# A third of the low-part subtractions moves from the Vector engine to the GpSimd engine

## The chip, the cores and the metric

The kernel runs on one core of a Trainium2 chip. A core has five engines that run their own instruction streams side by side and meet only in semaphores: PE (matrix products and transposes), ACT (activations and copies), DVE (elementwise work and reductions), POOL (GpSimd, elementwise work here) and SP (which only issues the loads). The metric is the time of one execution in microseconds (us). Before the change it is 2818.44 us, the median of three runs from 2817.79 to 2818.89.

## The reference, cut to what matters

Two blocks of two layers each, on 256 tokens of width 1024, all in 32-bit floats. Every layer is a feed-forward network, a mixer (three kinds of attention in block 1; a gated linear recurrence and a windowed attention in block 2), and a second feed-forward network:

```python
# block 1, per layer (rms_norm before and after each part)
x = x + 0.5 * rms_norm(swiglu(rms_norm(x, g1), wg, wu, wd), g1post)
x = x + rms_norm(hybrid_mixer(rms_norm(x, g2), ...), g2post)
x = x + 0.5 * rms_norm(swiglu(rms_norm(x, g3), wg2, wu2, wd2), g3post)
# block 2, per layer (norm before each part only)
x = x + 0.5 * swiglu_2(rmsnorm(x, n1), w_in, w_out)
x = x + merged @ w_out[l]
x = x + 0.5 * swiglu_2(rmsnorm(x, n3), w_in3, w_out3)
```

The weights are read once each, about 480 MB.

## The kernel before, in words

**Products in two parts.** PE multiplies a rounded 32-bit format. To keep precision every weight tile is split: ACT rounds `raw` to `w_high`, and another engine computes `w_low` = `raw` - `w_high`. Each product is then three products, x_high by w_high, x_high by w_low, and x_low by w_high (line 317, 24 matmuls of 512 columns for a unit).

**Units and slots.** The weights stream in units of 128 x 2048 values. A unit passes through one of three slots, 0, 1 and 2, each with its own `raw`, `w_high` and `w_low`. For a unit the order is: SP loads `raw` when the slot's last `w_low` is done (semaphore `low_done`); ACT writes `w_high` (line 298) when PE has finished the slot's last unit (`slot_used`); `w_low` follows on `high_done`; PE waits for `low_done`. In steady flow the slots take turns. In a mixer the unit numbered u+2 is split in step u, so slot 2 holds units 2, 6, 9, 12 and so on, and its splits fall in the steps 4, 7, 10, 13, ... . A mixer of block 1 has 40 units, one of block 2 has 52. In a feed-forward network slot 2 holds the first half of each up-projection; it has 11 uses there.

**Who computes w_low.** DVE does (line 303), in its program order between its other work; only the first unit in slot 1 at each of the 12 boundaries between parts is done by POOL (line 309). POOL's other work is small: powers for the norms (`rstd` line 387, `rsy` line 606, `rstd_a` line 1678, `rstd_o` line 1674), one square (line 1144), and the differences `decay` (line 1669) in the mixer of block 2.

**A boundary in block 1.** The result of a part is added to the residual in two halves of 128 tokens (tt = 0, 1). For each half: ACT sums squares (576), DVE makes `msy` (593, 594), POOL its power `rsy` (606), DVE adds to `x_res` in two instructions (601), PE transposes the new residual (333), ACT and DVE split it into `xT_high` and `xT_low` (350, 359). Then ACT's squares, DVE's `ms` (364) and POOL's `rstd` (387) close the norm. The transposes of half 1 stand in PE's queue in the middle of the products of half 0. In block 2 there is no such norm: DVE adds directly from PSUM (line 585).

**The mixer of block 2.** In steps 9 to 26 a chain of levels runs beside the projections: POOL `decay` (1669), ACT exponentials, DVE `decayed` (1500, 1501), PE (1279), DVE `hg_att` (1519). From step 22 DVE also norms and rotates the attention's queries and keys (1610, 1612, 1555 to 1561), which waits for POOL's `rstd_a`; PE transposes them (673) at the ends of units 25, 27, ... 35. At step 31 DVE writes `hg_gate` (1630), which PE transposes at the end of unit 32.

Of the kernel before, what the change touches and what calls it, by code (L numbers as in the profile page):

```python
# [37 lines left out]
SLOTS = 3  # L38
# [99 lines left out]
def build(nc, t):  # L138
    ctx = ExitStack()
    with ctx:  # L140
# [156 lines left out]
            act.wait_ge(slot_used[slot], use(blk, slot, lay, k))  # L297
            nc.scalar.activation(wh[slot][:], raw[slot][:], ACT.Copy).then_inc(high_done[slot], 1)  # L298

        def split_low(dve, blk, slot, lay, k):  # L300

            dve.wait_ge(high_done[slot], use(blk, slot, lay, k + 1 - FREE))
            nc.vector.tensor_tensor(wl[slot][:], raw[slot][:], wh[slot][:].bitcast(F32), ALU.subtract).then_inc(low_done[slot], 1)  # L303

        def split_low_lead(pool, blk, lay, k):

            slot = LEAD[1]
            pool.wait_ge(high_done[slot], use(blk, slot, lay, k + 1 - FREE))
            nc.gpsimd.tensor_tensor(wl[slot][:], raw[slot][:], wh[slot][:].bitcast(F32), ALU.subtract).then_inc(low_done[slot], 1)  # L309

        def product(pe, outs, xhi, xlo, slot, col, n, start, stop, tiles=range(TT)):

# [175 lines left out]
        def ffn_dve(dve, blk, lay, f):  # L488
            (sa, sb), sd = UP, DN
            b = [ffn_use(blk, f, s) for s in range(SLOTS)]  # L490

            def low(slot, k):
                split_low(dve, blk, slot, lay, b[slot] + k)

            def hidden(i):
                sums = acc[isinstance(i, int) and i == 0]
                dve.wait_ge(silu_done, at(lay, 22, FSTEPS * f + 1) + i)
                for tt in range(TT):
                    h = nc.vector.scalar_tensor_tensor(hid[:, tt, :], sums[tt][:, FC:2 * FC], rstd[:, tt:tt + 1],  # L499
                                                       sil[:, tt, :], ALU.mult, ALU.mult)  # L500
# [24 lines left out]
        def ffn_pool(pool, blk, lay, f):
            norm_pool(pool, lay, 2 * f)

        def ffn_sp(sp, blk, lay, f):
            gate_w, up_w, down_w, up_col = t["ffn"][blk][f]
# [454 lines left out]
        def mix1_dve(dve, lay):  # L984
# [4 lines left out]
            def table(col):  # L989
                return kblk[:, col:col + TT * 8].rearrange("p (t e) -> p t e", t=TT).unsqueeze(2).broadcast_to((P, TT, 8, 8))  # L990

            split_low(dve, 1, slot_of(2), lay, mix_use(2))
            dve.wait_ge(kblk_in, at(lay, 16, 16))
            for u in range(MIX1 + 1):

# [66 lines left out]
                if u in (14, 15):  # L1062
# [1 line left out]
                    dve.wait_ge(oTh_done, at(lay, 6, i + 1))  # L1064
                    nc.vector.scalar_tensor_tensor(oTl[0][:, 2 * i:2 * i + 2, :], wk[2][:].rearrange("p (k n) -> p k n", k=2), gdiff[:],
                                                   oTh[0][:, 2 * i:2 * i + 2, :].bitcast(F32), ALU.mult, ALU.subtract).then_inc(oTl_done, 1)
                if 0 < u < MIX1 - 1:
                    split_low(dve, 1, slot_of(u + 2), lay, mix_use(u + 2))

                h = u - DIFF0 - 1  # L1070
                if 0 <= h < NDI:
# [65 lines left out]
                                                xh[:, kt:kt + 2, :].bitcast(F32), ALU.subtract).then_inc(mTl_done, 1)  # L1137

        def mix1_pool(pool, lay):
            norm_pool(pool, lay, 1)  # L1140
            for u in range(MIX1):
                if u == 12:
                    pool.wait_ge(o_out, at(lay, 6, 2))
                    nc.gpsimd.tensor_tensor(osq[:], onat[0][:], onat[0][:], ALU.mult).then_inc(osq_done, 1)
                if u == 12:
                    pool.wait_ge(od_ms, at(lay, 1, 1))
                    nc.gpsimd.tensor_tensor(rsd[:], msd[:], neghalf[:, 0:8], ALU.pow).then_inc(od_pow, 1)
# [330 lines left out]
        def mix2_dve(dve, lay):  # L1478
# [5 lines left out]
            l2 = cols[:, C2_LB:C2_LB + 2 * HG_HEADS].rearrange("p (l h) -> p l h", l=2)  # L1484
            link(dve, nc.vector.tensor_tensor(lbm[:], l2[:, 0, :], l2[:, 1, :], ALU.max))
            nc.vector.tensor_tensor(lbe[:], l2, lbm[:].unsqueeze(1).broadcast_to((P, 2, HG_HEADS)), ALU.subtract).then_inc(lbw, 1)
            split_low(dve, 2, slot_of(2), lay, mix_use(2))
            for u in range(MIX2 + 1):

                n = u - HG0  # L1490
# [58 lines left out]
                if odd == 0 and 0 <= a < 6:  # L1549
# [9 lines left out]
                        r = nc.vector.tensor_tensor(rsq[:, tt, :].rearrange("p (h d) -> p h d", d=DH), x[:, tt, :, :], cos, ALU.mult)  # L1559
                    link(dve, r)  # L1560
                    nc.vector.tensor_tensor(stg[a % 2][:], rsq[:], rtm[:], ALU.add).then_inc(rope_done2, 1)
                if 0 < u < MIX2 - 1:
                    split_low(dve, 2, slot_of(u + 2), lay, mix_use(u + 2))
                if u == 1:

                    dve.wait_ge(lbx, at2(lay, 1, 1))
# [87 lines left out]
                                                xh[:, kt:kt + 2, :].bitcast(F32), ALU.subtract).then_inc(mTl_done2, 1)  # L1654

        def mix2_pool(pool, lay):
            norm_pool(pool, lay, 1)
            for u in range(MIX2):

                n = u + 1 - HG0  # L1660
                if 0 <= n < NHG and 0 < n % LEVELS < LEVELS - 1:
                    hf, lev = divmod(n, LEVELS)
                    L = 1 << (lev - 1)
                    g = gc[:, 4 * hf:4 * hf + 4, :].rearrange("p h (b l) -> p (h b) l", l=2 * L)
                    if lev == 1:
                        pool.wait_ge(g_done, at2(lay, 2, hf + 1))
                    if (LEVELS - 1) * hf + lev > 1:
                        pool.wait_ge(A_done, at2(lay, 2 * (LEVELS - 1), (LEVELS - 1) * hf + lev - 1))
                    nc.gpsimd.tensor_tensor(dl[:].rearrange("p h (b l) -> p (h b) l", l=2 * L), g,  # L1669
                                            g[:, :, L - 1:L].broadcast_to((P, 4 * SEQ // (2 * L), 2 * L)), ALU.subtract).then_inc(diff_ready, 1)  # L1670
                for hf, step in ((0, HG0 + LEVELS + 1), (1, HG0 + NHG + 1)):
                    if u == step:
                        pool.wait_ge(oh_ms, at2(lay, 2, hf + 1))
                        nc.gpsimd.tensor_tensor(rso[:], mso[:], neghalf[:, 0:8], ALU.pow).then_inc(oh_pow, 1)
                a, odd = divmod(u - AQ0, 2)
                if odd == 0 and 0 <= a < 6:
                    pool.wait_ge(ams_done, at2(lay, 6, a + 1))
                    nc.gpsimd.tensor_tensor(rsa[:], msa[:], neghalf[:, 0:8], ALU.pow).then_inc(apow_done, 1)  # L1678
# [88 lines left out]

        @block.vector
        def _(dve):
            for s in range(SLOTS):  # L1770
                dve.sem_inc(low_done[s], FREE)
            dve.sem_inc(x_ready, LOADED)
            norm_dve(dve, 0, 0, 0)
            for s in LEAD:
                split_low(dve, 1, s, 0, 0)
            norm_dve(dve, 0, 0, 1)
            for blk in (1, 2):
                with dve.Fori((blk - 1) * LAYERS, blk * LAYERS) as lay:
                    per = LINKS[blk]
                    chain.update(n=0, lay=lay, per=per, off=0 if blk == 1 else LAYERS * (LINKS[1] - LINKS[2]))  # L1780

                    def boundary(f):

                        for tt in range(TT):
                            post_dve(dve, blk, lay, f, tt)
                            norm_dve(dve, lay, f + 1, tt)

                    ffn_dve(dve, blk, lay, 0)
                    boundary(0)
                    t_mix[blk]["dve"](dve, lay)  # L1790
                    boundary(1)
                    ffn_dve(dve, blk, lay, 1)
                    boundary(2)
                links[blk] = chain["n"]

        @block.gpsimd
        def _(pool):
            nc.gpsimd.memset(neghalf[:], -0.5).then_inc(const_set, 1)
            pool.wait_ge(const_set, 1)
            for blk in (1, 2):  # L1800
                with pool.Fori((blk - 1) * LAYERS, blk * LAYERS) as lay:
                    ffn_pool(pool, blk, lay, 0)
                    post_pool(pool, blk, lay, 0, 0)
                    split_low_lead(pool, blk, lay, FSTEPS)
                    post_pool(pool, blk, lay, 0, 1)
                    t_mix[blk]["pool"](pool, lay)
                    post_pool(pool, blk, lay, 1, 0)
                    split_low_lead(pool, blk, lay, ffn_use(blk, 1, LEAD[1]))
                    post_pool(pool, blk, lay, 1, 1)
                    ffn_pool(pool, blk, lay, 1)  # L1810
                    post_pool(pool, blk, lay, 2, 0)
                    split_low_lead(pool, blk, lay, ffn_use(blk, 1, LEAD[1]) + FSTEPS)
                    post_pool(pool, blk, lay, 2, 1)
        assert links == LINKS, links

# [104 lines left out]
```

## Time and profile before

| | |
|---|---|
| median of three runs | 2818.44 us |
| the profiled execution, its own time | 2818.44 us |
| its span in the trace | 2816.6 us |
| PE busy | 2777.5 us (99%) |
| DVE busy | 1665.0 us (59%) |
| ACT busy | 1446.8 us (51%) |
| POOL busy | 181.4 us (6%) |
| w_low on DVE | 438 instructions, 1018.0 us |
| w_low on POOL | 12 instructions, 56.2 us |

The span runs from the first to the last recorded instruction. Busy shares are averages over the whole execution. A row of the timeline gives start, duration, engine, line, operation, output and inputs, and in brackets how long the engine was idle just before and who released it.

### The profile page before, as it was taken

The numbers are of one execution on the slowest core, as the hardware profiler recorded it, in microseconds if no ns is written. First come the engines' busy times: TensorE is split into PE (matmuls) and PEld (weight loads), VectorE is DVE, ScalarE is ACT, GpSimd is POOL, SyncE is SP. The second block draws the span as 40 slices with busy tenths as digits, with TensorE's granted clock in tenths as the row PEclk, the third lists the DMA queues.
The fourth block names the chain that finished last, engine by engine and source line by source line (L and its number), as shares of the span: only waits on it lengthen the run. The fifth ranks groups of instructions, "written<-read, shape, count | busy, mean of one in ns | idle before, by whom it ended". The sixth has DMA issues, their size and how long they took to land.

```text
span 2816.6 us, 38196 instructions
## 1 busy us (share of the span) xinstructions
PE 2777.5 (99%) x13248; PEld 2295.3 (81%) x13248; DVE 1665.0 (59%) x1961; ACT 1446.8 (51%) x2018; POOL 181.4 (6%) x89
## 2 busy tenths in 40 slices
PE   8999999999999999999999999999999999999999
PEld 6888788887887788888888888888878888888887
DVE  4556656545546656545545779555454467875555
ACT  5446455444445555544445657554444465665444
POOL 0000000000001000100000121010000012210100
PEclk9999999999999999999999999999999999999999
DMA  6555345555565444555555544446555654444553
GB/s 219 187 177 185 125 145 172 194 186 169 191 201 176 134 137 170 179 187 178 194 188 195 165 150 140 160 137 207 185 174 183 215 180 135 135 169 141 180 183 119
DMA packets 314893, 482.17 MB, mean 171 GB/s; under 512 B 15360, under 2 KB 195968, under 8 KB 314496
## 3 DMA queue, kind: packets, MB, share of 16 engines
q1 hardware_dynamic: 314752, 480.37, 51.5%
q8 instruction: 78, 1.28, 0.2%
q14 instruction: 63, 0.52, 0.1%
HBM read 479.26 MB, written 1.05 MB: 171 GB/s over the span
## 4 chain that ended last, share of the span: by engine, by line
issue 76%; PE 18%; POOL 3%; DVE 2%; ACT 0%; POOLq 0%; DVEq 0%; ACTq 0%
PE bank L317 15%; PE bank L1279 1%; POOL w_low L309 1%; DVE w_low L303 1%; POOL rstd L387 1%; POOL rstd_a L1678 1%; DVE hg_att L1519 0%; PE bank L333 0%; PE bank L1274 0%; PE bank L673 0%; ACT xT_high L350 0%; ACT squares L353 0%; DVE decayed L1501 0%; DVE stage L1612 0%; DVE rope_sq L1559 0%
## 5 line engine op out<-in xcount | busy, mean ns | idle before, releaser
L303 DVE TENSOR_TENSOR w_low<-raw,w_high 128x2048 fp32r<-128x2048 f32 x438 | 1018.0, 2327 | 574.1 <-ACT w_high L298 567.5
L298 ACT ACTIVATE w_high<-raw 128x2048 fp32r<-128x2048 f32 x451 | 861.4, 1914 | 559.7 <-PE bank L317 556.6
L317 PE MATMUL bank<-w_high,xT_high 128*128 128x512 f32 x2688 | 1066.0, 397 | 18.0 <-DVE w_low L303 12.7
L317 PE MATMUL bank<-w_high,xT_low 128*128 128x512 f32 x2688 | 1049.5, 390 | 0.0
L317 PE MATMUL bank<-w_low,xT_high 128*128 128x512 f32 x2688 | 1048.6, 390 | 0.0
L317 PEld LDWEIGHTS bank<-w_high,xT_high 128*128 128x128 f32 x2688 | 505.8, 188 | 136.8 <-issue 21.2
L317 PEld LDWEIGHTS bank<-w_high,xT_low 128*128 128x128 f32 x2688 | 505.5, 188 | 108.1
L317 PEld LDWEIGHTS bank<-w_low,xT_high 128*128 128x128 f32 x2688 | 506.2, 188 | 101.0
L460 ACT ACTIVATE silu<-bank,rstd 128x256 f32<-128x256 f32 x176 | 73.8, 471 | 288.5 <-PE bank L317 288.5
L317 PE MATMUL bank<-w_high,hT_high 128*128 128x512 f32 x640 | 206.4, 404 | 0.0
L317 PE MATMUL bank<-w_high,hT_low 128*128 128x512 f32 x640 | 199.2, 392 | 0.0
L317 PE MATMUL bank<-w_low,hT_high 128*128 128x512 f32 x640 | 198.6, 392 | 0.0
L468 ACT ACTIVATE hT_high<-bank 128x256 fp32r<-128x256 f32 x160 | 60.6, 384 | 228.0 <-PE bank L317 171.5
L499 DVE SCALAR_TENSOR_TENSOR hidden<-bank,rstd,silu 128x256 f32<-128x256 f32 x176 | 77.1, 480 | 166.9 <-ACT silu L460 166.9
L317 PEld LDWEIGHTS bank<-w_low,hT_high 128*128 128x128 f32 x640 | 120.1, 188 | 27.6
L317 PEld LDWEIGHTS bank<-w_high,hT_low 128*128 128x128 f32 x640 | 120.2, 188 | 26.5
L317 PEld LDWEIGHTS bank<-w_high,hT_high 128*128 128x128 f32 x640 | 114.3, 189 | 19.0
L309 POOL TENSOR_TENSOR w_low<-raw,w_high 128x2048 fp32r<-128x2048 f32 x12 | 56.2, 4685 | 954.2 <-ACT w_high L298 954.2
L506 DVE TENSOR_TENSOR hT_low<-bank,hT_high 128x256 fp32r<-128x256 f32 x160 | 66.7, 421 | 80.3 <-ACT hT_high L468 80.3
L606 POOL TENSOR_TENSOR rsy<-msy,neghalf 128x1 f32<-128x1 f32 x12 | 6.6, 547 | 1067.3 <-DVE msy L594 1067.3
L1669 POOL TENSOR_TENSOR decay<-log_decay 128x1024 f32<-128x1024 f32 x28 | 58.1, 2073 | 243.4 <-DVE decayed L1501 172.3
L359 DVE SCALAR_TENSOR_TENSOR xT_low<-bank,cols,xT_high 128x128 fp32r<-128x128 f32 x128 | 34.6, 344 | 41.8 <-ACT xT_high L350 41.8
(249 smaller groups left out, 2274.8 us busy)
## 6 DMA issues: line engine op xcount, KB each, us to landing
raw<-in_w_in SPq DMA_DIRECT2D x288, 512.0 KB, 4.4
raw<-in_ffn_w_in SPq DMA_DIRECT2D x176, 512.0 KB, 4.5
raw<-in_ffn_wg SPq DMA_DIRECT2D x88, 512.0 KB, 3.9
raw<-in_ffn_wu SPq DMA_DIRECT2D x88, 512.0 KB, 4.9
raw<-in_ffn_wd SPq DMA_DIRECT2D x88, 512.0 KB, 4.1
raw<-in_ffn_w_out SPq DMA_DIRECT2D x88, 512.0 KB, 4.2
raw<-in_w_out SPq DMA_DIRECT2D x32, 512.0 KB, 4.0
raw<-in_w_branch_a SPq DMA_DIRECT2D x16, 512.0 KB, 3.9
```

What stands on the lines that cost most here:

```text
L298: nc.scalar.activation(wh[slot][:], raw[slot][:], ACT.Copy).then_inc(high_done[slot], 1)
L303: nc.vector.tensor_tensor(wl[slot][:], raw[slot][:], wh[slot][:].bitcast(F32), ALU.subtract).then_inc(low_done[slot], 1)
L309: nc.gpsimd.tensor_tensor(wl[slot][:], raw[slot][:], wh[slot][:].bitcast(F32), ALU.subtract).then_inc(low_done[slot], 1)
L317: mm = pe.matmul(o[:, 0:n], x[:, rows], w[slot][:, col + j * n:col + (j + 1) * n], start=start and first, stop=stop and last)
L359: nc.vector.scalar_tensor_tensor(xl[:, kt, tt * P:(tt + 1) * P], wk[2 * tt + kt // 4][:, (kt % 4) * P:(kt % 4 + 1) * P], gain(n, kt), xh[: ...
L387: nc.gpsimd.tensor_tensor(rstd[:], ms[:], neghalf[:, 0:TT], ALU.pow).then_inc(rstd_done, 1)
L460: a = nc.scalar.activation(sil[:, tt, :], sums[tt][:, 0:FC], ACT.Silu, scale=rstd[:, tt:tt + 1])
L468: nc.scalar.activation(dst[:, k, :], ps[2 + k][:, 0:SEQ], ACT.Copy).then_inc(hTh_done, 1)
L499: h = nc.vector.scalar_tensor_tensor(hid[:, tt, :], sums[tt][:, FC:2 * FC], rstd[:, tt:tt + 1], sil[:, tt, :], ALU.mult, ALU.mult)
L506: nc.vector.tensor_tensor(dst[:, k, :], ps[2 + k][:, 0:SEQ], high[:, k, :].bitcast(F32), ALU.subtract).then_inc(hTl_done, 1)
L1279: mm = pe.matmul(late[0], Av[:, h, cs], late[1], start=True, stop=True)
L1669: nc.gpsimd.tensor_tensor(dl[:].rearrange("p h (b l) -> p (h b) l", l=2 * L), g, g[:, :, L - 1:L].broadcast_to((P, 4 * SEQ // (2 * L), 2 * ...
```

## The change

All uses of slot 2 (`POOLS = 2`) have their `w_low` computed by POOL instead of DVE: 11 in each feed-forward network, 13 in a mixer of block 1 and 17 in one of block 2, 148 in all. The operation, its tiles and its semaphores are the same; `split_low` now takes the engine. In POOL's stream the new instruction stands ahead of the power of the norm (`rstd`) at the start of each part, in a loop in the feed-forward networks, and in the mixers in the same step as it had on DVE, ahead of that step's `rstd_o` and `rstd_a` and behind its `decay`.

```diff
+POOLS = 2
...
-        def split_low(dve, blk, slot, lay, k):
-
-            dve.wait_ge(high_done[slot], use(blk, slot, lay, k + 1 - FREE))
-            nc.vector.tensor_tensor(wl[slot][:], raw[slot][:], wh[slot][:].bitcast(F32), ALU.subtract).then_inc(low_done[slot], 1)
-
-        def split_low_lead(pool, blk, lay, k):
-
-            slot = LEAD[1]
-            pool.wait_ge(high_done[slot], use(blk, slot, lay, k + 1 - FREE))
-            nc.gpsimd.tensor_tensor(wl[slot][:], raw[slot][:], wh[slot][:].bitcast(F32), ALU.subtract).then_inc(low_done[slot], 1)
+        def split_low(eng, ops, blk, slot, lay, k):
+
+            eng.wait_ge(high_done[slot], use(blk, slot, lay, k + 1 - FREE))
+            ops.tensor_tensor(wl[slot][:], raw[slot][:], wh[slot][:].bitcast(F32), ALU.subtract).then_inc(low_done[slot], 1)
...
             def low(slot, k):
-                split_low(dve, blk, slot, lay, b[slot] + k)
+                if slot != POOLS:
+                    split_low(dve, nc.vector, blk, slot, lay, b[slot] + k)
...
         def ffn_pool(pool, blk, lay, f):
+            split_low(pool, nc.gpsimd, blk, POOLS, lay, ffn_use(blk, f, POOLS))
             norm_pool(pool, lay, 2 * f)
+            with pool.Fori(0, FSTEPS - 1) as i:
+                split_low(pool, nc.gpsimd, blk, POOLS, lay, ffn_use(blk, f, POOLS) + 1 + i)
...
-                if 0 < u < MIX1 - 1:
-                    split_low(dve, 1, slot_of(u + 2), lay, mix_use(u + 2))
+                if u < MIX1 - 1 and slot_of(u + 2) != POOLS:
+                    split_low(dve, nc.vector, 1, slot_of(u + 2), lay, mix_use(u + 2))
...
         def mix1_pool(pool, lay):
+            split_low(pool, nc.gpsimd, 1, POOLS, lay, mix_use(2))
             norm_pool(pool, lay, 1)
...
+                if 0 < u < MIX1 - 1 and slot_of(u + 2) == POOLS:
+                    split_low(pool, nc.gpsimd, 1, POOLS, lay, mix_use(u + 2))
...
         def mix2_pool(pool, lay):
+            split_low(pool, nc.gpsimd, 2, POOLS, lay, mix_use(2))
             norm_pool(pool, lay, 1)
...
+                if 0 < u < MIX2 - 1 and slot_of(u + 2) == POOLS:
+                    split_low(pool, nc.gpsimd, 2, POOLS, lay, mix_use(u + 2))
```

The mixer of block 2 has the same edit on DVE as that of block 1, and the start-up counts of `low_done` move with their slots.

POOL's stream at the boundary from the mixer of block 1 to the second feed-forward network, before (the digit behind a tile's name is its slot):

```order
L606 TENSOR_TENSOR rsy<-msy,neghalf 128x1
L308 REGISTER_ALU
L309 TENSOR_TENSOR w_low1<-raw1,w_high1 128x2048
L605 REGISTER_ALU
L606 TENSOR_TENSOR rsy<-msy,neghalf 128x1
L386 REGISTER_ALU
L387 TENSOR_TENSOR rstd<-ms,neghalf 128x2
```

and after:

```order
L605 TENSOR_TENSOR rsy<-msy,neghalf 128x1
L303 REGISTER_ALU
L304 TENSOR_TENSOR w_low1<-raw1,w_high1 128x2048
L604 REGISTER_ALU
L605 TENSOR_TENSOR rsy<-msy,neghalf 128x1
L303 REGISTER_ALU
L304 TENSOR_TENSOR w_low2<-raw2,w_high2 128x2048
L381 REGISTER_ALU
L382 TENSOR_TENSOR rstd<-ms,neghalf 128x2
```

A subtraction for slot 2 now stands directly behind the second `rsy` and ahead of `rstd`; before, DVE had it behind `ms`.

DVE's stream in step 31 of the mixer of block 2, before (`hg_v` is PSUM times a small tile, `stage` the attention's keys, `hg_gate` the gate):

```order
L1602 TENSOR_SCALAR ms_a<-ss_a 128x8
L1621 TENSOR_TENSOR hg_v<-bank,rstd_o 128x2x2x128 x2
L303 TENSOR_TENSOR w_low<-raw,w_high 128x2048
L1610 TENSOR_TENSOR stage_0_107<-stage_0_107,rstd_a 128x1024
L619 REGISTER_ALU
L1612 TENSOR_TENSOR stage_0_107<-stage_0_107,cols 128x1024
L619 REGISTER_ALU
L1630 TENSOR_TENSOR hg_gate<-hg_gate,hg_v 128x2x512 x2
```

and after:

```order
L1602 TENSOR_SCALAR ms_a<-ss_a 128x8
L1621 TENSOR_TENSOR hg_v<-bank,rstd_o 128x2x2x128 x2
L1610 TENSOR_TENSOR stage_0_107<-stage_0_107,rstd_a 128x1024
L618 REGISTER_ALU
L1612 TENSOR_TENSOR stage_0_107<-stage_0_107,cols 128x1024
L618 REGISTER_ALU
L1630 TENSOR_TENSOR hg_gate<-hg_gate,hg_v 128x2x512 x2
```

The subtraction ahead of the keys' norm is gone from DVE; on POOL it stands behind the `rstd_a` for which line 1610 waits.

## Rows read from the trace of the kernel before

**Rows 1.** The page's first part: busy us, share of the span, instructions.
```profile
PE 2777.5 (99%) x13248; PEld 2295.3 (81%) x13248; DVE 1665.0 (59%) x1961; ACT 1446.8 (51%) x2018; POOL 181.4 (6%) x89
```

**Rows 2.** Waits of PE: waiting, releaser; us in total, times, longest us.
```profile
PE bank L317 <- DVE w_low L303: 12.7, 3, 7.8
...
PE bank L1312 <- ACT exp_att L1459: 3.6, 4, 1.4
...
PE bank L673 <- DVE o_diff L1123: 2.3, 2, 1.1
...
PE bank L782 <- DVE w_diff L1081: 1.0, 2, 0.5
```

**Rows 3.** Groups of instructions: busy us, mean ns, idle before and releaser.
```profile
L303 DVE TENSOR_TENSOR w_low<-raw,w_high 128x2048 fp32r<-128x2048 f32 x438 | 1018.0, 2327 | 574.1 <-ACT w_high L298 567.5
...
L309 POOL TENSOR_TENSOR w_low<-raw,w_high 128x2048 fp32r<-128x2048 f32 x12 | 56.2, 4685 | 954.2 <-ACT w_high L298 954.2
```

**Rows 4.** Timeline of the first feed-forward loop, DVE and PE.
```profile
37.49 2.29 DVE L303 TENSOR_TENSOR w_low<-raw,w_high 128x2048 fp32r<-128x2048 f32 x1 [0.47 <-ACT w_high L298]
...
43.02 0.60 PE L418 MATMUL bank<-konst,hidden 128*128 128x128 f32 x4
```

**Rows 5.** Timeline of the boundary at 478 to 489 us, DVE, then POOL.
```profile
478.39 0.15 DVE L593 TENSOR_TENSOR msy<-ssy 128x1 f32<-128x1 f32 x1
...
482.75 2.16 DVE L359 SCALAR_TENSOR_TENSOR xT_low<-bank,cols,xT_high 128x128 fp32r<-128x128 f32 x8 [1.94 <-ACT xT_high L350]
...
485.42 1.00 DVE L593 TENSOR_TENSOR msy<-ssy 128x1 f32<-128x1 f32 x1
...
487.28 1.42 DVE L601 SCALAR_TENSOR_TENSOR x_res<-post,rsy,x_res 128x512 f32<-128x512 f32 x2
...
481.77 4.64 POOL L309 TENSOR_TENSOR w_low<-raw,w_high 128x2048 fp32r<-128x2048 f32 x1 [2.41 <-ACT w_high L298]
486.69 0.55 POOL L606 TENSOR_TENSOR rsy<-msy,neghalf 128x1 f32<-128x1 f32 x1 [0.29 <-DVE msy L594]
```

**Rows 6.** Timeline around 1678 and 1697 us, mixer of block 2, DVE, then POOL.
```profile
1697.17 0.69 DVE L1500 TENSOR_TENSOR decayed<-decay,hqT 128x512 f32<-128x512 f32 x1
1697.77 0.69 DVE L1501 TENSOR_TENSOR decayed<-decay,hkT 128x512 f32<-128x512 f32 x1
...
1678.27 1.64 POOL L1678 TENSOR_TENSOR rstd_a<-ms_a,neghalf 128x8 f32<-128x8 f32 x1 [2.31 <-DVE ms_a L1602]
...
1697.34 2.01 POOL L1678 TENSOR_TENSOR rstd_a<-ms_a,neghalf 128x8 f32<-128x8 f32 x1 [6.12 <-DVE ms_a L1602]
```

**Rows 7.** Timeline of the boundary at 206 us, ACT, DVE, PE's weight loads.
```profile
206.49 1.98 ACT L298 ACTIVATE w_high<-raw 128x2048 fp32r<-128x2048 f32 x1
...
208.51 1.42 DVE L601 SCALAR_TENSOR_TENSOR x_res<-post,rsy,x_res 128x512 f32<-128x512 f32 x2
...
209.98 0.42 PEld L333 LDWEIGHTS bank<-konst,x_res 128*128 128x128 f32 x4 [0.24 <-DVE x_res L601]
```

**Rows 8.** PE at 674 us; then stretches: us, PE busy (count), granted clock, DMA.
```profile
674.36 0.49 PE L317 MATMUL bank<-w_high,xT_high 128*128 128x512 f32 x1 [1.88 <-DVE xT_low L359]
...
674.00:680.00 6.00, 5.64 (x18) 0.72 0.55 178
688.00:696.00 8.00, 5.47 (x24) 1.00 0.50 155
```

**Rows 9.** Timeline of DVE at the turn of the layer loop.
```profile
688.33 2.29 DVE L303 TENSOR_TENSOR w_low<-raw,w_high 128x2048 fp32r<-128x2048 f32 x1 [3.06 <-issue]
```

**Rows 10.** Timeline of the mixer of block 2, steps 28 to 35, DVE and PE.
```profile
1727.18 0.17 DVE L1602 TENSOR_SCALAR ms_a<-ss_a 128x8 f32<-128x8 f32 x1 [2.54 <-ACT o_sq L1427]
...
1747.94 1.09 PE L673 MATMUL bank<-konst,hg_gate 128*128 128x128 f32 x8 [0.68 <-DVE hg_gate L1630]
...
1764.02 1.22 DVE L1561 TENSOR_TENSOR stage<-rope_sq,rope_tm 128x1024 f32<-128x1024 f32 x1
...
1767.06 1.03 PE L673 MATMUL bank<-konst,stage 128*128 128x128 f32 x8
```

More of the change, by code:

```diff
@@ L990, in table @@
                 return kblk[:, col:col + TT * 8].rearrange("p (t e) -> p t e", t=TT).unsqueeze(2).broadcast_to((P, TT, 8, 8))
-            split_low(dve, 1, slot_of(2), lay, mix_use(2))
             dve.wait_ge(kblk_in, at(lay, 16, 16))
@@ L1486, in mix2_dve @@
             nc.vector.tensor_tensor(lbe[:], l2, lbm[:].unsqueeze(1).broadcast_to((P, 2, HG_HEADS)), ALU.subtract).then_inc(lbw, 1)
-            split_low(dve, 2, slot_of(2), lay, mix_use(2))
             for u in range(MIX2 + 1):
@@ L1561, in mix2_dve @@
                     nc.vector.tensor_tensor(stg[a % 2][:], rsq[:], rtm[:], ALU.add).then_inc(rope_done2, 1)
-                if 0 < u < MIX2 - 1:
-                    split_low(dve, 2, slot_of(u + 2), lay, mix_use(u + 2))
+                if u < MIX2 - 1 and slot_of(u + 2) != POOLS:
+                    split_low(dve, nc.vector, 2, slot_of(u + 2), lay, mix_use(u + 2))
                 if u == 1:
@@ L1769, in _ @@
         def _(dve):
-            for s in range(SLOTS):
+            for s in (0, 1):
                 dve.sem_inc(low_done[s], FREE)
@@ L1774, in _ @@
             for s in LEAD:
-                split_low(dve, 1, s, 0, 0)
+                split_low(dve, nc.vector, 1, s, 0, 0)
             norm_dve(dve, 0, 0, 1)
@@ L1798, in _ @@
             nc.gpsimd.memset(neghalf[:], -0.5).then_inc(const_set, 1)
+            pool.sem_inc(low_done[POOLS], FREE)
             pool.wait_ge(const_set, 1)
@@ L1803, in _ @@
                     post_pool(pool, blk, lay, 0, 0)
-                    split_low_lead(pool, blk, lay, FSTEPS)
+                    split_low(pool, nc.gpsimd, blk, LEAD[1], lay, FSTEPS)
                     post_pool(pool, blk, lay, 0, 1)
@@ L1807, in _ @@
                     post_pool(pool, blk, lay, 1, 0)
-                    split_low_lead(pool, blk, lay, ffn_use(blk, 1, LEAD[1]))
+                    split_low(pool, nc.gpsimd, blk, LEAD[1], lay, ffn_use(blk, 1, LEAD[1]))
                     post_pool(pool, blk, lay, 1, 1)
@@ L1811, in _ @@
                     post_pool(pool, blk, lay, 2, 0)
-                    split_low_lead(pool, blk, lay, ffn_use(blk, 1, LEAD[1]) + FSTEPS)
+                    split_low(pool, nc.gpsimd, blk, LEAD[1], lay, ffn_use(blk, 1, LEAD[1]) + FSTEPS)
                     post_pool(pool, blk, lay, 2, 1)
```

## The prediction

> **What bounds the kernel now.** Start with the page's busy shares: PE is busy for 2777.5 of 2816.6 us [rows 1], so nothing off PE's path can gain more than the 39 us in which it is idle, and what stalls PE is paid in full. Then the waits of PE [rows 2]: only a few of them are for DVE's work, and w_low has three, 12.7 us, the longest of 7.8 at the start where the first load ends late; that one stays. Then the groups [rows 3]: a w_low takes 2.33 us on DVE and 4.69 on POOL. DVE sat waiting for w_high ahead of its w_low, 567.5 us in all, so DVE is not late on average. Last the timelines of the places where DVE is late or where POOL meets it [rows 4 to 10]. Those decide.
>
> **What moves.** 148 subtractions leave DVE (148 x 2.33 = 344 us) and go to POOL (148 x 4.69 = 693 us, which takes it from 181 to some 875 us, 31% of the span). Neither engine is the bound. What counts is where the longer instruction is waited for, and what it keeps out.
>
> **Steady flow costs nothing.** In a feed-forward loop slot 2's subtraction starts at 37.49. On POOL it would end near 42.2, while PE is still ahead of the transposes at 43.02 that stand inside the unit before the next use of slot 2 [rows 4]. The load that follows is issued 2.4 us later; a slot's turn is three units long, and SP serves the slots in turn, so this stays hidden. Without that cover each of the 80 loop turns would cost up to 2.4 us; I leave that out of the range.
>
> **The port.** At 485.42 DVE's msy, a sum of two single numbers, takes 1.00 us where the same line at 478.39 takes 0.15; it ends at 486.42, when POOL's w_low ends (481.77 + 4.64 = 486.41) [rows 5]. Both its inputs are in SBUF. The eight xT_low at 482.75, with one input in PSUM, ran beside the same POOL instruction in 2.16 us, unhindered. So a DVE instruction with two SBUF inputs stands still until POOL's is over.
>
> The Trainium skill, in "SBUF — State Buffer", section "Who interferes with whom", says the same as a rule: the port pair is an exclusive lock for a whole instruction, and issue order decides who waits. A model of shared bandwidth would charge each such meeting a fraction; the row above goes with the lock, and so does my sum.
>
> Who gets it between two DVE instructions that follow on each other? At 1697.34 POOL's rstd_a came up while line 1500 was running with line 1501 right behind. It took 2.01 us, against 1.64 at 1678.27 where nothing ran beside it at its start; the 0.37 more end with line 1500 at about 1697.8, and had it waited for line 1501 too it would be about 1.0 [rows 6]. So POOL slips in between. This rests on one pattern, seen once in each layer, with a short reader.
>
> **Boundaries of block 1.** The second rsy ends at 487.24 and the two halves of x_res start at 487.28 (two SBUF inputs, 1.42 us for both) [rows 5]. After the change slot 2's subtraction stands directly behind this rsy, and its w_high is ready by then. At 206 us w_high ends at 208.47 and the first x_res starts at 208.51 [rows 7]: POOL comes up some 0.05 us later and takes the port ahead of the second. PE waits for that very x_res already: 0.24 us at 209.98 [rows 7], so there is no slack. Each such meeting holds x_res, and with it the transposes and PE, for 4.64 less the 0.1 or so by which the reads end before the instruction: 4.5 us. There are six such boundaries (two layers, three parts). Five should collide. The sixth is the turn of the layer loop, where DVE needed 3.06 us to issue its next instruction [rows 9]; if POOL's turn takes over 1.4 us, x_res is through. Bounds for one boundary: 0 (POOL late) to 4.7. Taken: 5 x 4.5 = 22.5 us, near the upper end because behind a mixer [rows 5] POOL has nothing left to wait for when rsy ends. Block 2 adds x_res from PSUM, one SBUF input: nothing.
>
> **The clock.** Behind a gap of 1.88 us at 674.36 the granted clock averaged 0.72 over 674 to 680, so a part of it at the lower of its two levels (1.2 instead of 2.4 GHz). Behind the gap of about 2.5 us at 688 it stayed at 1.00 [rows 8]. One fall costs 6 x 0.28 = 1.7 us. I take 1.6 for each of the five new gaps of 4.5 us, 8.0 us; bounds 0 and 11 (with the gaps of the mixers).
>
> **Mixer of block 2.** From 1697 to 1772 DVE runs almost without a pause, mostly on rotations and norms whose inputs are both in SBUF. There a subtraction on POOL keeps DVE out for 4.69 and spares it 2.33: DVE loses 2.36. The slot 2 steps are 22, 25, 28, 31 and 34: 5 x 2.36 = 11.8 us. Against it stand the 2.54 us in which DVE was idle at 1727.18, and the end: line 1561 ended at 1765.24 and PE used it at 1767.06, 1.8 us of slack. At hg_gate there is none, PE waited 0.68 us there (1747.94) [rows 10]. 11.8 - 2.5 - 1.8 = 7.5 us for a layer, 15.0 for two. Bounds: 0, if rstd_a and the rotations happen to miss POOL's stretches, and 11.8 x 2 = 23.6. The levels in steps 10 to 21 are delayed too, by under 1 us as the steps lie, and no wait of PE for them stands in its list: nothing, or 2 us at most.
>
> **Mixer of block 1.** In step 7 PE waits 0.5 us for w_diff [rows 2]; the subtraction on POOL ends about where line 1078 wants to read, and adds about 1 us: 2.0 for two layers, bounds -1.0 (that wait gone) and 9.
>
> **What goes.** At the two turns of the layer loop PE waits for slot 2's w_low, which DVE issues late [rows 9]: 12.7 - 7.8 = 4.9 us [rows 2]. On POOL it is ready 5 us earlier; what comes next, DVE's hidden, is not waited for by PE in the half unit that follows. PE's waits for o_diff (2.3 us, w_low stood ahead of it in step 13) and the larger of the exp_att waits (2 x 1.4, step 37) go as well [rows 2]. Sum 4.9 + 2.3 + 2.8 = 10.0 us; bounds 0 and 11.
>
> **Sum**, on the profiled execution, whose own time of 2818.44 is also the median: 22.5 + 8.0 + 15.0 + 2.0 - 10.0 = 37.5 us more, 2856 us.
>
> **The rivals.**
> 1. POOL does not slip in between two DVE instructions, so a meeting hurts only where POOL comes first. For: rows 6 show it once, with a short reader; at 206 us DVE is ahead by 0.05 us. Against: the 0.37 us. Then only the two boundaries after a mixer collide: 2 x 6.1 + 15.0 + 2.0 - 10.0 = +19, 2838 us.
> 2. More of it: the sixth boundary collides too (+6.1) and four large gaps of the second mixers bring the clock down (+6.4): +50, 2868 us. For: no slack anywhere on PE. Against: the turn of the loop.
> 3. The other side: POOL's start behind rsy takes longer than the 0.8 us that the first x_res needs, so x_res is always through, and the relief of DVE in the mixers outweighs the lock. Then only the 10.0 us of waits go: 2808 us. It decides at POOL's gap between rsy and w_low: under 0.1 us I expect, above 0.8 us this rival is right. For: no row shows POOL with a ready instruction of this size behind a power. Against: rsy itself starts 0.28 us behind a w_low, with DVE's msy still to be finished in between [rows 5].
> 4. The change moves work and PE does not notice, losses and gains within 5 us of each other: 2818 us. Against: rows 5.
>
> **How the numbers follow.** Main case 0.50 (2856, its own range 2845 to 2866), rival 1 0.25, rival 2 0.12, rival 3 0.08, rival 4 0.05. The range from 2828 to 2874 holds the first three with their bounds and leaves out the last two. A change under 0.2% (5.6 us) can't be told from none here: faster 0.08, same 0.05, slower 0.87.
>
> **What would show it.** Right: at five boundaries of block 1 an x_res of some 5 us beside a POOL w_low, PE waits for x_res of line 601 rising from 1.8 us to over 20, granted clock below 1 behind them; in the second mixer waits of PE for hg_gate and stage of 3 us; no wait for w_low at the turns of the loop. Wrong: x_res at 0.75 us each, or the POOL w_low starting over 0.8 us behind rsy; PE waits for POOL's w_low in the loops, which would mean that steady flow was not covered.

## The result and the profile after

The changed kernel takes 2865.68 us (median of four runs, 2865.07 to 2867.71) against 2818.66 (the kernel before, now a median of four): 1.0164 times the kernel before, with an interval from 1.0151 to 1.0175. It is slower by 47 us. The forecast was 2856, so it named the side and held the time in its range, and was 10 us short. The profiled execution went from a span of 2816.6 to one of 2862.9 us, 46.3 more.

The page's first part, which answers [rows 1]:

```profile
PE 2791.3 (98%) x13248; PEld 2306.4 (81%) x13248; DVE 1437.7 (50%) x1813; ACT 1446.7 (51%) x2018; POOL 854.8 (30%) x237
```

DVE lost 227 us of work and not the 344 that the subtractions take alone, because its record of a blocked instruction counts the standstill as busy. POOL rose to 854.8 us. PE's idle time went from 39 to 72 us, and PE's busy time rose by 13.8, nearly all of it matmuls at the lower clock (13.3 in the table below).

PE's waits (us in total, times, longest us), which answer [rows 2]:

```profile
PE bank L328 <- DVE x_res L600: 25.4, 10, 4.3
PE bank L312 <- DVE w_low L304: 7.8, 1, 7.8
PE bank L672 <- DVE hg_gate L1630: 7.1, 2, 3.6
PE bank L1280 <- DVE hg_att L1519: 6.3, 4, 1.7
...
PE bank L781 <- DVE w_diff L1079: 3.2, 2, 1.6
...
PE bank L672 <- DVE stage L1561: 2.5, 1, 2.5
...
PE bank L312 <- POOL w_low L304: 2.0, 6, 0.4
PE bank L1269 <- DVE hg_att L1519: 1.8, 2, 0.9
PE bank L1313 <- ACT exp_att L1460: 0.7, 2, 0.3
```

Four kinds of wait are new or have grown: x_res, hg_gate and stage, hg_att, and w_diff. Only 7.8 us of waiting for w_low are left, the start. o_diff is gone from the list. The wait for POOL's own w_low stayed at 2.0 us: POOL, with an instruction twice as long, was never late. It was in the way.

One boundary, at 208 us, which answers [rows 5, 7]; the timeline's columns are start, us, engine and line. DVE's first x_res, then POOL, then PE:

```profile
208.13 5.09 DVE L600 SCALAR_TENSOR_TENSOR x_res<-post,rsy,x_res 128x512 f32<-128x512 f32 x1
...
207.54 0.55 POOL L605 TENSOR_TENSOR rsy<-msy,neghalf 128x1 f32<-128x1 f32 x1 [0.29 <-DVE msy L593]
208.15 4.52 POOL L304 TENSOR_TENSOR w_low<-raw,w_high 128x2048 fp32r<-128x2048 f32 x1
...
213.27 1.87 PE L328 MATMUL bank<-konst,x_res 128*128 128x128 f32 x8 [4.24 <-DVE x_res L600]
```

x_res took 0.75 us before and takes 5.09 now, until POOL's subtraction ends at 212.67 and half a microsecond of its own work is done. PE stands for 4.24 us.

The turn of the layer loop, which answers [rows 9], again DVE, POOL, PE:

```profile
687.83 0.75 DVE L600 SCALAR_TENSOR_TENSOR x_res<-post,rsy,x_res 128x512 f32<-128x512 f32 x1
688.49 5.05 DVE L600 SCALAR_TENSOR_TENSOR x_res<-post,rsy,x_res 128x512 f32<-128x512 f32 x1
...
687.92 5.08 POOL L304 TENSOR_TENSOR w_low<-raw,w_high 128x2048 fp32r<-128x2048 f32 x1
...
693.60 0.66 PE L328 MATMUL bank<-konst,x_res 128*128 128x128 f32 x4 [2.38 <-DVE x_res L600]
```

POOL came up 0.67 us behind the start of rsy instead of 0.61, so the first x_res had already begun. POOL got the port between the two, and the second x_res stood still. PE had been held for 1.7 us at 686 already, so it arrived later and waited 2.38.

Granted clock (stretch, us, PE busy with its count, clock, DMA, GB/s), which answers [rows 8]:

```profile
212.00:218.00 6.00, 4.73 (x18) 0.72 0.42 159
496.00:504.00 8.00, 6.28 (x20) 0.57 0.42 136
...
1806.00:1812.00 6.00, 4.77 (x18) 0.72 0.20 56
2530.00:2538.00 8.00, 5.52 (x17) 0.57 0.40 131
```

Behind each of the six boundaries, and at two places in the block-2 mixers, a stretch ran partly at the lower level, 1.2 GHz (a mean clock of 0.57 or 0.72 in all eight). The dip that the kernel before had at 674 [rows 8] is gone; at the same place, now 686, the clock is full:

```profile
686.00:692.00 6.00, 4.84 (x22) 1.00 0.51 178
```

Both programs issue the same 13248 matmuls in the same order, so each can be held against its twin. How far PE lags behind the kernel before is then a curve, and each place where it climbs is one term of the sum:

| term | forecast | measured |
|---|---|---|
| PE held by x_res, five boundaries | 22.5 | 21.5 (4.3, 4.2, 4.3, 4.2, 4.4) |
| the sixth, turn of the loop | 0 | 2.5 |
| lower clock at boundaries, less the dip that went | 8.0 | 9.1 (10.8 less 1.7) |
| block-2 mixers, dense stretch | 15.0 | 13.8 |
| block-2 mixers, steps 10 to 21 | 0 (2 at most) | 4.6 |
| lower clock in the block-2 mixers | 0 | 4.2 |
| w_diff | 2.0 | 2.2 |
| waits that go: turns, exp_att, o_diff | -10.0 | -11.0 |
| the start and small drifts | 0 | -0.6 |
| sum | 37.5 | 46.3 |

A step of the curve is a little larger than the wait that the list shows at the same place: 1.3 us for each o_diff that the list has at 1.1. The expectations of experiments 1 to 3 use somewhat different sizes (23.3 for x_res at six boundaries, 8.2 for the clock there, 4.9 for the turns, 18.6 and 3.9 for the mixers, where the curve has 24.0, 9.1, 5.2, 18.4 and 4.2); no choice between their rivals hangs on that.

The clock terms belong to these two traces and don't simply add. In experiments 1 and 2 below, where the boundaries no longer hold PE, the same waits in the block-2 mixers bring lower clock at other and more places, 9.2 and 5.9 us in place of 4.2. The dip at 674 is there in the trace of experiment 2 and missing in those of 1, 8 and 9.

Two victims in the mixer of block 2, in DVE's, POOL's and PE's timelines, first ahead of the dense stretch, then in it, where [rows 6, 10] are from:

```profile
1657.83 5.10 DVE L1501 TENSOR_TENSOR decayed<-decay,hkT 128x512 f32<-128x512 f32 x1
...
1657.54 4.84 POOL L304 TENSOR_TENSOR w_low<-raw,w_high 128x2048 fp32r<-128x2048 f32 x1 [4.26 <-ACT w_high L299]
...
1664.41 1.77 PE L1280 MATMUL bank<-decayed 128*128 128x64 f32 x14 [1.70 <-DVE hg_att L1519]
...
1777.26 5.63 DVE L1610 TENSOR_TENSOR stage<-stage,rstd_a 128x1024 f32<-128x1024 f32 x1 [0.56 <-POOL rstd_a L1681]
...
1775.59 1.64 POOL L1681 TENSOR_TENSOR rstd_a<-ms_a,neghalf 128x8 f32<-128x8 f32 x1 [10.18 <-DVE ms_a L1602]
1777.19 4.62 POOL L304 TENSOR_TENSOR w_low<-raw,w_high 128x2048 fp32r<-128x2048 f32 x1
```

The second victim has the boundary's pattern: POOL delivers a small power that DVE waits for, and takes the port with its own next instruction 0.07 us ahead of the DVE instruction that this power releases.

### The profile page after: what moved, and what is told of

Same layout as the page of the kernel before. It is cut to its first block, busy times and chain, and to the rows that moved or that the text cites. A ratio compares the mean times of both kernels' runs of the same rounds, so it can differ in the third digit from the quotient of the medians.

```text
span 2862.9 us, 38428 instructions
## 1 busy us (share of the span) xinstructions
PE 2791.3 (98%) x13248; PEld 2306.4 (81%) x13248; DVE 1437.7 (50%) x1813; ACT 1446.7 (51%) x2018; POOL 854.8 (30%) x237
## 4 chain that ended last, share of the span: by engine, by line
issue 66%; PE 20%; POOL 10%; DVE 3%; ACT 1%; POOLq 0%; DVEq 0%; ACTq 0%
PE bank L312 17%; POOL w_low L304 9%; PE bank L1280 1%; DVE decayed L1501 1%; DVE hg_att L1519 1%; DVE stage L1610 0%; DVE w_low L304 0%; PE bank L672 0%; DVE x_res L600 0%; POOLq L524 0%; POOL rstd_a L1681 0%; ACT w_high L299 0%; PE bank L328 0%; PE bank L1275 0%; DVE decayed L1500 0%
## 5 line engine op out<-in xcount | busy, mean ns | idle before, releaser
L304 POOL TENSOR_TENSOR w_low<-raw,w_high 128x2048 fp32r<-128x2048 f32 x160 | 742.7, 4643 | 1664.6 <-ACT w_high L299 1664.2
L304 DVE TENSOR_TENSOR w_low<-raw,w_high 128x2048 fp32r<-128x2048 f32 x290 | 676.3, 2335 | 347.3 <-ACT w_high L299 346.9
L328 PE MATMUL bank<-konst,x_res 128*128 128x128 f32 x208 | 33.6, 308 | 32.4 <-DVE x_res L600 25.4
L1280 PEld LDWEIGHTS bank<-decayed 128*128 128x128 f32 x448 | 53.8, 191 | 10.7 <-issue 9.0
```

The costliest lines, as they stand in the source:

```text
L304: ops.tensor_tensor(wl[slot][:], raw[slot][:], wh[slot][:].bitcast(F32), ALU.subtract).then_inc(low_done[slot], 1)
L328: tr = pe.transpose(wk[2 * tt + kt // 4][:, (kt % 4) * P:(kt % 4 + 1) * P], X[:, tt, kt * P:(kt + 1) * P], ident)
L1280: mm = pe.matmul(late[0], Av[:, h, cs], late[1], start=True, stop=True)
```

## The experiments

All of them are edits of the changed kernel unless said otherwise. Times are medians; the ratios are to the kernel before on the same chip, with 95% intervals.

**1. The first subtraction of each part back on DVE**

```diff
-                if slot != POOLS:
+                if slot != POOLS or (isinstance(k, int) and k == 0):
@@ ffn_pool, mix1_pool, mix2_pool
-            split_low(pool, nc.gpsimd, ..., POOLS, lay, ...)
@@ mix1_dve, mix2_dve
+            split_low(dve, nc.vector, ..., POOLS, lay, mix_use(2))
```

> The changed kernel with one part undone: the first slot-2 subtraction of each part (12 in the program) is back on DVE, where it stood before; the other slot-2 subtractions (FFN loops and mixers) stay on POOL. Port theory: the changed kernel's PE waits for x_res go (23.3 us more than before, at six boundaries) and with them the low granted clock behind them (8.2 us net); the w_low waits at the two turns of the layer loop come back (4.9 us). 2865.7 - 23.3 - 8.2 + 4.9 = 2839. Rival, load theory: POOL's work costs by its amount (shared bandwidth), so 12 of 160 instructions give back 12/160 of 47 us, 3.5 us: 2862.

Measured: 2840.84 us, ratio 1.0073 (1.0057 to 1.0088). PE's waits for x_res fall back to 1.8 us, and its waits for w_low are the old ones again:

```profile
PE bank L312 <- DVE w_low L304: 12.7, 3, 8.0
```

Twelve of POOL's 160 subtractions carry 25 of the 47 us, and that is net of the 5 us at the turns that came back. The amount of work on POOL doesn't explain that; the place does.

**2. The same work on POOL, but behind x_res**

```diff
@@ ffn_pool (the mixers alike, with 1 for 2 * f)
+            pool.wait_ge(x_ready, at(lay, 12, LOADED + 4 * 2 * f))
             split_low(pool, nc.gpsimd, blk, POOLS, lay, ffn_use(blk, f, POOLS))
```

> The changed kernel with one added wait: POOL's first slot-2 subtraction of each part starts only when the last x_res of the boundary is done; the amount of work on POOL is the same. Port theory: the x_res stand still no longer, -23.3 us and -8.2 us of clock; the subtraction then runs beside xT_low, which reads PSUM, and ends 4.7 us behind x_res, while PE wants it 6.2 us behind, so the turns' 4.9 us stay gone: 2865.7 - 31.5 = 2834. Load theory: nothing changes, 2866. If the subtraction is too late instead, PE waits for POOL's w_low show it, up to 12 x 4 us.

Measured: 2834.87 us, ratio 1.0048 (1.0032 to 1.0063). The boundary at 208 us, DVE, then POOL:

```profile
208.27 1.42 DVE L601 SCALAR_TENSOR_TENSOR x_res<-post,rsy,x_res 128x512 f32<-128x512 f32 x2
210.95 2.16 DVE L354 SCALAR_TENSOR_TENSOR xT_low<-bank,cols,xT_high 128x128 fp32r<-128x128 f32 x8 [1.26 <-ACT xT_high L345]
...
209.85 4.63 POOL L304 TENSOR_TENSOR w_low<-raw,w_high 128x2048 fp32r<-128x2048 f32 x1 [1.61 <-DVE x_res L601]
```

Delaying the subtraction by 1.7 us brings back 31 us (33 by the two ratios). Both x_res are short again, and the eight xT_low, which read PSUM, run beside POOL in the same 2.16 us as ever. With the loops' and mixers' subtractions untouched, the boundary's share is settled.

**3. Block-2 mixers back on DVE, all but step 37**

```diff
@@ mix2_dve
-                if u < MIX2 - 1 and slot_of(u + 2) != POOLS:
+                if u < MIX2 - 1 and (slot_of(u + 2) != POOLS or u and u not in (37,)):
@@ mix2_pool
-                if 0 < u < MIX2 - 1 and slot_of(u + 2) == POOLS:
+                if u in (37,):
```

> The changed kernel with the slot-2 subtractions of the block-2 mixers back on DVE, all but the one of step 37 (15 of 17 a layer; the first of the part stays on POOL as well). My accounting of the two traces gives those steps 18.6 us of PE waits (hg_att 9.6, hg_gate and stage 9.0) and 3.9 us of low clock: 2865.7 - 22.5 = 2843. Forecast as recorded gave them 15.0 and no clock: 2851. Load theory: 30 of 160 instructions, 9 us: 2857.

Measured: 2843.09 us, ratio 1.0079 (1.0063 to 1.0094), 22.6 us under the changed kernel. hg_att and stage are gone from PE's waits, hg_gate is back at what it was, and at the place of the dip at 2530 the clock is full (first the stretch, then the wait):

```profile
2512.00:2520.00 8.00, 7.31 (x38) 1.00 0.29 111
```

```profile
PE bank L672 <- DVE hg_gate L1630: 1.4, 2, 0.7
```

So the mixers of block 2 cost 22.6 us (24 by the two ratios), not the 15.0 of the forecast.

**4. POOL's subtraction in four pieces**

```diff
+            width = 512 if ops is nc.gpsimd else 2048
+            for c in range(0, 2048, width):
+                low = ops.tensor_tensor(wl[slot][:, c:c + width], raw[slot][:, c:c + width],
+                                        wh[slot][:, c:c + width].bitcast(F32), ALU.subtract)
+            low.then_inc(low_done[slot], 1)
```

> The changed kernel with every POOL subtraction in four instructions of 512 columns, one behind the other. Lock for one instruction, with the port passed on between two: a blocked DVE instruction waits for a quarter, some 1.2 us, and two x_res at a boundary for up to two quarters; 1.2 to 2.4 instead of 4.0 at six boundaries, half or less of the mixers' 18.6 us, and less low clock: 2830 to 2845. Shared bandwidth, or POOL keeping the port from piece to piece: no change, 2866, or a little more for the fixed cost of 480 more instructions on POOL.

Measured: 2847.12 us (2840.43 to 2850.2), ratio 1.0096 (1.0079 to 1.0113). DVE, POOL and PE at the boundary at 209 us:

```profile
209.02 3.44 DVE L604 SCALAR_TENSOR_TENSOR x_res<-post,rsy,x_res 128x512 f32<-128x512 f32 x2
...
208.96 5.90 POOL L306 TENSOR_TENSOR w_low<-raw,w_high 128x512 fp32r<-128x512 f32 x4
...
210.84 0.66 PE L332 MATMUL bank<-konst,x_res 128*128 128x128 f32 x4 [0.91 <-DVE x_res L604]
212.52 0.66 PE L332 MATMUL bank<-konst,x_res 128*128 128x128 f32 x4 [1.01 <-DVE x_res L604]
```

The port changes hands between two instructions: each x_res waits for one piece and no more, PE 1.9 us instead of 4.2. Shared bandwidth, and POOL keeping the port from piece to piece, are both out. The gain is 18.6 us and just short of the forecast: a quarter takes 1.34 us, not 1.16, PE's waits for POOL's w_low rise from 2.0 to 4.9, and in the mixers PE's waits for hg_att, hg_gate and stage are still 11.4 us. Perhaps many DVE instructions in a row each meet a piece there; that isn't shown.

**5. A small instruction ahead of the first subtraction**

```diff
+        spare = sb("spare", [P, 1])
@@ ffn_pool, mix1_pool, mix2_pool, ahead of the first split_low
+            nc.gpsimd.tensor_tensor(spare[:], neghalf[:, 0:1], neghalf[:, 1:2], ALU.mult)
```

> The changed kernel with one POOL instruction on a 128x1 tile (some 0.5 us) ahead of the first slot-2 subtraction of each part, its result unused. The first x_res then has the port before POOL comes up. If POOL slips in between two DVE instructions that follow on each other, the second x_res (and not the first) takes 5 us at every boundary and PE waits 2.4 us as at the turn of the loop, instead of 4.2, at five boundaries: -9 us, 2857, and -0 to -6 of clock. If POOL gets the port only when DVE pauses (rival 1 as recorded), both x_res take 0.75 us and 31.5 us go: 2834.

Measured: 2874.86 us, ratio 1.0199 (1.0183 to 1.0214): 9 us slower than the changed kernel, which neither theory had. Two things had to be taken apart, so the tile was moved behind the arena, where it shifts nothing.

> The tiny-instruction run again, its 4-byte result now behind the arena, so that no other tile moves. Placement theory: the 9 us are gone. What stays is the question the run was made for: the second x_res stands still for 5 us instead of the first; PE needs both halves ahead of its next matmuls and waits 4.25 us for the second where it waited 4.2 for the first, so the time is that of the changed kernel, 2866. Rival (the instruction itself costs): 2875.

Measured: 2864.16 us, ratio 1.0158 (1.0142 to 1.0174). The 9 us were not the instruction's. DVE, POOL and PE at the first boundary of this run:

```profile
207.09 5.66 DVE L602 SCALAR_TENSOR_TENSOR x_res<-post,rsy,x_res 128x512 f32<-128x512 f32 x2
...
207.02 0.19 POOL L1140 TENSOR_TENSOR spare<-neghalf 128x1 f32<-128x1 f32 x1
207.16 5.04 POOL L305 TENSOR_TENSOR w_low<-raw,w_high 128x2048 fp32r<-128x2048 f32 x1
...
212.80 0.47 PE L329 MATMUL bank<-konst,x_res 128*128 128x128 f32 x1 [4.25 <-DVE x_res L602]
```

POOL comes up while the first x_res is running, waits for it (5.04 instead of 4.52 us) and takes the port ahead of the second, though that one follows directly. The pair takes the same 5.7 us, and PE, which needs both halves, waits just as long. Rival 1 of the prediction (POOL gets in only where DVE pauses) is refuted. The expectation for the first of these runs had read the turn's 2.38 us as the price of a blocked second half; it was PE's own delay there that shortened the wait.

**6. Where the 9 us came from: an unused tile of 32 bytes**

```diff
         neghalf = sb("neghalf", [P, 16])
+        pad = sb("pad", [P, 8])
```

> The changed kernel and an unused tile of 32 bytes a partition ahead of the arena (the region with hT, oT, the mixers' tiles), with no added instruction. The run with the tiny instruction was 9.2 us slower than the changed kernel, and its trace has the steps of matmuls fed from hT at 231.9 to 233.2 ns instead of about 229 to 230.5, while those fed from xT, which lies ahead of the added tile, keep 227. Placement theory: the shift alone does it, 2865.7 + 9 = 2875. Rival: the tiny instruction or POOL's start does it: 2866.

Measured: 2875.14 us, ratio 1.0193 (1.0177 to 1.0208). The shift alone does it. Then the other way, 64 bytes (`[P, 16]`) in the kernel before:

> The kernel before and an unused tile of 64 bytes a partition ahead of the arena, which brings its start from 64 past a multiple of 128 bytes to 0. In the kernel before the steps of the matmuls fed from hT are 229.0, 230.1 and 230.6 ns on average, against 227.2 to 227.6 for those fed from xT, whose tile starts on a multiple of 128. Placement theory: hT's steps fall to 227.5, 640 x (1.5 + 2.6 + 3.1) ns = 4.6 us, and the mixers' arena tiles give about 1 more: 2818.7 - 5.5 = 2813. Rival (only multiples of 64 matter): no change, 2819.

Measured: 2815.18 us, ratio 0.9980 (0.9971 to 0.9989), 4.5 us less. Matmuls fed from hT (busy us, mean ns), in the kernel before, where the arena starts 64 bytes past a multiple of 128:

```profile
L317 PE MATMUL bank<-w_high,hT_low 128*128 128x512 f32 x640 | 199.2, 392 | 0.0
L317 PE MATMUL bank<-w_low,hT_high 128*128 128x512 f32 x640 | 198.6, 392 | 0.0
```

in the changed kernel with 32 bytes added (96 past):

```profile
L313 PE MATMUL bank<-w_low,hT_high 128*128 128x512 f32 x640 | 201.0, 395 | 0.0
L313 PE MATMUL bank<-w_high,hT_low 128*128 128x512 f32 x640 | 200.4, 394 | 0.0
```

and in the kernel before with 64 added (0 past):

```profile
L318 PE MATMUL bank<-w_low,hT_high 128*128 128x512 f32 x640 | 198.3, 391 | 0.0
L318 PE MATMUL bank<-w_high,hT_low 128*128 128x512 f32 x640 | 197.7, 390 | 0.0
```

These durations overlap; the step from one matmul's start to the next's, where the price is paid, was for w_high with hT_low 230.1, 232.0 and 228.0 ns, for w_high with hT_high 230.6, 232.7 and 228.2, but for w_low with hT_high 229.0, 233.1 and 228.9: there the 64 bytes changed nothing. 640 of each make 5 of the 9.5 us and 3 of the 4.5; the rest lies elsewhere, in the mixers' tiles or in dips of the clock, and wasn't separated. The operand that moved is the stationary one, which PE loads from hT. What in the load makes the difference the runs don't show.

**7. The small instruction again, with a copy in place of the subtraction**

```diff
@@ ffn_pool, mix1_pool, mix2_pool: the first subtraction, behind the small instruction
-            split_low(pool, nc.gpsimd, blk, POOLS, ...)
+            nc.gpsimd.tensor_copy(wl[slot][:], raw[slot][:]).then_inc(low_done[slot], 1)
```

> Control for the tiny-instruction run: the same program, but the first slot-2 w_low of each part is on POOL a copy of raw (one SBUF input) instead of raw minus w_high (two), so those units' low parts are not the reference's. If any POOL instruction on SBUF holds the port: the second x_res stands still for as long as the copy takes, 2857 less what the copy is shorter. If only two-input POOL instructions hold it: both x_res 0.75 us at all six boundaries, 2834.

Measured: 2850.83 us, ratio 1.0111 (1.0096 to 1.0127); its twin is the 2874.86 of experiment 5, with the same placement (there the small instruction stands ahead of POOL's wait for w_high, here behind it). This kernel leaves out the subtraction in those units, so its output isn't the reference's. DVE, then POOL:

```profile
208.51 3.07 DVE L607 SCALAR_TENSOR_TENSOR x_res<-post,rsy,x_res 128x512 f32<-128x512 f32 x2
...
208.68 2.36 POOL L311 CAST w_low<-raw 128x2048 fp32r<-128x2048 f32 x1
```

A POOL instruction with a single SBUF input holds the port as well: the pair of x_res takes 3.07 us instead of 1.42. The wait follows the length of POOL's instruction: PE's longest wait for x_res is 1.6 us beside 2.36 us of POOL, and 4.3 beside 5.04 in the twin (both records hold POOL's own wait for the first x_res).

**8. Only the loops on POOL**

The first subtractions as in experiment 1; in both mixers the set of steps on POOL is empty, as in experiment 3.

> Only the slot-2 subtractions of the FFN loops are on POOL (88 instructions); the first of each part and all of the mixers are on DVE as before. Forecast as recorded, steady flow costs nothing: 2818.7, within 0.1% of the kernel before, and no PE wait for POOL's w_low. Load theory: 88/160 of 47 = 26 us more: 2845. Port theory with a victim in the loop (hidden and hT_low read PSUM, so none expected): each meeting that PE notices would show 80-fold.

The loops have 80 such instructions, not the 88 written there. Measured: 2823.21 us, ratio 1.0015 (1.0006 to 1.0024). PE has no new wait in any loop, so steady flow is free. But the time isn't quite that of the kernel before. PE's lag climbs at one place, the turn of the loop in block 2: 2.2 us of waiting, where DVE issued its first subtraction late, and 2.3 us of lower clock behind it. Against that the dip at 674 of the kernel before isn't there, 1.9 us less. DVE in this run and in the kernel before, then the clock in this run:

```profile
2083.57 2.29 DVE L304 TENSOR_TENSOR w_low<-raw,w_high 128x2048 fp32r<-128x2048 f32 x1 [5.05 <-issue]
```

```profile
2083.23 2.29 DVE L303 TENSOR_TENSOR w_low<-raw,w_high 128x2048 fp32r<-128x2048 f32 x1 [2.85 <-issue]
```

```profile
2084.00:2090.00 6.00, 4.08 (x10) 0.50 0.45 149
```

Why issuing took 5.05 us here and 2.85 there stays open; the same instruction in experiment 1 cost PE no more than before.

**9. What the accounting recommends**

Loops on POOL, the first of each part behind x_res, step 13 of the block-1 mixer and step 37 of the block-2 mixer on POOL, everything else on DVE: the edits of experiments 2 and 3, with the sets (13,) and (37,).

> What the accounting recommends: slot 2's subtractions on POOL in the FFN loops, the first of each part behind x_res, step 13 of the block-1 mixer and step 37 of the block-2 mixer; all others back on DVE. Port theory: only the gains stay: turns 4.9, o_diff 2.2, exp_att 2.8 = 9.9 us. 2818.7 - 9.9 = 2809, faster than the kernel before by 0.35%. Load theory: about 98 of 160 instructions are on POOL and cost 29 us, less the gains: 2838. If the FFN loops are not free after all, it lands between.

Measured: 2806.48 us, ratio 0.9950 (0.9937 to 0.9964). It beats the kernel before by 0.5%, 14 us (10 to 18 by the interval), where 10 were expected. In this trace PE ends 13.2 us earlier than in that of the kernel before: 11.0 are the waits that go, and most of the rest is the dip at 674, which isn't there. PE's waits:

```profile
PE bank L312 <- DVE w_low L304: 8.5, 1, 8.5
...
PE bank L328 <- DVE x_res L601: 1.8, 4, 0.5
...
PE bank L1315 <- ACT exp_att L1462: 0.7, 2, 0.3
```

The waits for w_low at the turns and for o_diff are gone, exp_att fell from 3.6 to 0.7, x_res stayed at 1.8.

> The best assignment so far (FFN loops, first subtractions behind x_res, steps 13 and 37 on POOL) with the same 64 bytes ahead of the arena. If both effects are there and add up: 2806.5 - 5.5 = 2801. If placement at 64 bytes does nothing: 2806.5.

Measured: 2803.04 us, ratio 0.9938 (0.9925 to 0.9952), the fastest of all. The 64 bytes give some 3 us here and gave 4.5 in the kernel before. The intervals of the two ratios overlap, so the times alone don't show that the effects add up; the trace says so, with the step for w_high with hT_low at 228.0 ns here too.

## Why the prediction was right, and where it was not

**Steady flow** cost nothing: right, shown by experiment 8.

**The lock** was right, down to the turn of the port between two instructions, shown by experiments 2, 4, 5 and 7. Its list of victims was too short. The prediction spoke of DVE instructions with two SBUF inputs. The line below, a tensor_scalar with one, took up to 4022 ns instead of 165 beside POOL's subtraction (ns, least, median, most):

```profile
L1602 DVE TENSOR_SCALAR ms_a<-ss_a x12: 163/165/4022, 1708.5 to 2539.5; 128x8 f32<-128x8 f32 x12
```

The Trainium skill, in "SBUF — State Buffer", section "Who interferes with whom", names tensor_scalar among the operations that can, when their operands meet certain conditions, enter a mode that uses both port pairs, and says that tensor_reduce on trn2 never contends. The trace agrees with both: neg_max_att, a reduction over SBUF, took 0.55 us beside POOL and alone.

**The boundaries.** The place and the price were right; the detail was not. It is the first x_res that is held, not the second, and PE loses 4.2 to 4.4 us, not 4.5 (five: 21.5 for 22.5). That the wrong half cost the same isn't luck: PE needs both, and experiment 5 gives the same time with the second one held. The step that failed is the sixth boundary: the forecast let it escape because DVE takes 3.06 us to issue there [rows 9], and took POOL to be as slow at the turn. POOL was 0.06 us later than elsewhere. It cost 2.5 us of waiting. That was rival 2's first half.

**The clock.** Dips at the boundaries: 9.1 for 8.0, six of them and not five. The step that failed is that the sum gave the gaps of the mixers nothing: two dips, at waits of 2.5 and 3.5 us, cost 4.2 us. That was rival 2's second half, put at 6.4. Together with the turn and the 4.6 us below this is why the time lies nearer to rival 2 (2868) than to the main case; the cover that the forecast saw in the turn and in short gaps wasn't there.

**The mixers of block 2.** The dense stretch was sized well, 13.8 for 15.0. The mis-sized term is steps 10 to 21, put at nothing "or 2 us at most" because no wait of PE for them stood in the list of before: they cost 4.6 us. A wait that isn't in a list only says that there is some slack; how much has to be read from each DVE chain, and at 1657 a delay of 4.4 us left 1.7 for PE to wait.

**The mixer of block 1** came out at 2.2 for 2.0. The instruction held is not line 1078 itself but the small tensor_scalar ahead of it, which gives line 1078 its factor; it stands until POOL's subtraction ends at 258.55. After, then before:

```profile
257.08 1.50 DVE L1072 TENSOR_SCALAR inv_sum_lam<-inv_sum,lam 128x2 f32<-128x2 f32 x1
```

```profile
251.89 0.23 DVE L1074 TENSOR_SCALAR inv_sum_lam<-inv_sum,lam 128x2 f32<-128x2 f32 x1
```

**What goes** was right, 11.0 for 10.0, and experiment 9 shows that it can be had alone.

Experiment 3 measures the block-2 mixers' whole as 22.6 us and experiment 2 the boundaries' as 30.8, or 24 and 33 by the ratios to the kernel before on the same chip, each some 5 us either way. With the block-1 mixer's 2.2, which no run takes back by itself, and less the 11.0 that go, they make 45 to 48 of the 47.

## What to carry to other kernels

Before work is moved to an engine that shares a port, look at what stands ahead of it in that engine's stream: a long instruction directly behind a small result that the other engine waits for is a collision on every pass, and here it cost nothing to let it wait 1.7 us longer. Ask of each place who is late there and by how little, since 25 of the 47 us hung on 12 of 160 instructions. When a probe needs a tile of its own, put it behind all the others.

## What was not expected of the hardware

- The start of the tile that PE's stationary operand is loaded from: 0, 64 or 96 bytes past a multiple of 128 gave a step of 228.0, 230.1 or 232.0 ns for one of the three products (for another, 0 and 64 were alike), over the whole kernel 4.5 us less and 9.5 us more than at 64.
- The record of a DVE instruction starts before it has the port: x_res is recorded from 208.13, POOL's subtraction from 208.15, and it is x_res that stood still. Order in the records, at hundredths of a microsecond, isn't order at the port.
- Four POOL instructions of 512 columns take 1.34 us each, some 16% more in all than one of 2048 (4.64).
